# Two transformer blocks in one kernel: bias by VectorE, a reordered start and last output block, unread matmuls

### Which function is being tuned?

```python
def reference(...):
    # block 1, layer A: stick-breaking attention; then x += rms_norm(out); x += (p @ w_pp) * sigmoid(x @ w_pg)
    # block 1, layer B: latent attention with rope (mla_attention), same residual_update
    x = first_block(...)
    # block 2: half differential attention, half short convolution, then the feed-forward
    return second_block(x, ...)

def second_block(x, ...):                      # one layer
    hn = rms_norm_2(x, norm_mix_pre[l])
    q, k, v, gate_b, gate_c, hc = jnp.split(hn @ w_in[l], split_at, axis=-1)
    a = diff_attention(q, k, v, lam, rel_bias)      # (softmax(q1k1+bias) - lam*softmax(q2k2+bias)) v, 8 heads
    a = rms_norm_2(a, subln_gain[l], SUBLN_EPS) * (1.0 - lambda_init)
    c = gate_b * short_conv(gate_c * hc, conv_w[l])
    c = rms_norm_2(c, conv_norm_gain[l])
    mix = jnp.concatenate([a, c], axis=-1) @ w_out[l]
    x = x + rms_norm_2(mix, norm_mix_post[l])
    hn = rms_norm_2(x, norm_ffn_pre[l])
    f = (jax.nn.silu(hn @ w_gate[l]) * (hn @ w_up[l])) @ w_down[l]
    return x + rms_norm_2(f, norm_ffn_post[l])
```

### Which lines change?

Parts of it, in the order of the program:

- x is loaded in six pieces instead of four and two of the first product's chunks hold one tile of x each; x's third piece is fetched behind the first half chunk. The constants' load moves from ScalarE's queue to GpSimd's, behind the last piece of x. From the fifth tile on, ScalarE copies the transposed x.
- The last output projection has its blocks cut as `OUTB2`, the first two interleaved. Its last block (`solo`) has each tile in a bank as three products of 256 columns, is squared straight from PSUM, and the sums over the blocks before it are made inside it.
- In the third attention q is written backwards, and VectorE adds the bias (`c_bias`) in place of the `flip` products; ScalarE takes the square and copy of `c_pv`.
- The convolution's taps and its last products are separate units; the latent norm's high halves are a unit of their own; products inside `a_cum` and `b_scores` change order; two banks swap among the last projections of a layer.
- Matmuls whose result nobody reads: `idle` (11 at the start, 18 behind the sums of the last block) and `lead` (one ahead of the first product of nine groups). The earlier `lone` one goes.

```diff
-                for n_, (t0, nt) in enumerate(OUTB):
-                    g = Group(f"{name}{n_}", src, P * t0, nt, kts, xs, x, per=8 // nt, dst=dst[:, t0:t0 + nt, :])
-                    pl.dense(g)
+                gs = [Group(f"{name}{n_}", src, P * t0, nt, kts, xs, x, per=8 // nt, dst=dst[:, t0:t0 + nt, :],
+                            lead=n_ == 1, solo=(norm, t0 // 2) in APART) for n_, (t0, nt) in enumerate(blocks_of(norm))]
+                for n_, (t0, nt) in enumerate(blocks_of(norm)):
+                    g = gs[n_]
+                    if g.solo:
+                        pl.begin(g)
+                        while g.fed < len(g.kts) - g.per:
+                            pl.feed(g)
+                        do("ones_acc", norm, 6, bank=[6])()
+                        pl.rest(g)
...
+            pl.put("idle", 2, "first")
             do("gain0", bank=[7], frees=[(7, ("gain0",))])()
+            pl.put("idle", 3, "first")
             xfetch(0)()
+            pl.put("idle", 2, "first")
             xfetch(2)()
+            pl.put("idle", 4, "first")
             xgain(0)()
-            xfetch(4)()
+            pl.splits(1)
             xgain(2)()
+            pl.bg.append(task(xfetch(4)))
...
+                    if first and g.lead and j == 0 and t == 0:
+
+                        mm(ps[:, b, 0:S], C["ones"], C["cos"], True)
...
-                    if g.one:
+                    if g.solo:
+
+                        o = ps[:, b, 0:S]
+                        mm(o, wh, g.xs[:, k, 0:S], first and j == 0)
+                        mm(o, wh, g.xs[:, k, S:2 * S])
+                        m = mm(o, wl, g.xs[:, k, 0:S])
...
                     else:
-                        mm(ps[:, b, 0:S], C["ones"], ACC[:, 0, :], True)
-                        mm(ps[:, b, 0:S], C["ones"], ACC[:, 1, :])
-
+
+                        pe.wait_ge(at("sqhalf", norm))
+                        mm(ps[:, b, 0:S], C["ones"], SQ[:, 0, :])
                         pe.wait_ge(at("sq", norm, i))
-                        mm(ps[:, b, 0:S], C["ones"], SQ[:, 0, :])
                         mm(ps[:, b, 0:S], C["ones"], SQ[:, 1, :]).then_inc(*ev(summed_sq, ("ones", norm)))
-                elif kind == "lone":
-                    pe.wait_ge(at(*args[0]))
-                    mm(ps[:, 7, 0:S], C["ones"], C["cos"], True).then_inc(*ev(summed_sq, ("lone",)))
+                        idle(18, norm)
...
-                        mm(ps[:, b, 0:P], q[:, 0:P], k[:, 0:P], True)
-                        mm(ps[:, b, P:384], q[:, P:S], k)
-                        mm(ps[:, b, 0:P], C["flip"], RT[:, hd, P:S])
-                        m = mm(ps[:, b, P:384], C["flip"], RT[:, hd, :])
+
+                        mm(ps[:, b, 0:P], q[:, P:S], k[:, 0:P], True)
+                        m = mm(ps[:, b, P:384], q[:, 0:P], k)
...
+                elif kind == "c_bias":
+                    hd, = args
+                    dv.wait_ge(at("scores", "C", hd), at("in", "rt"))
+                    tt(ps[:, 6:8, 0:P], ps[:, 6:8, 0:P], bc(RT[:, hd, P:S]), ALU.add)
+                    tt(ps[:, 6:8, P:384], ps[:, 6:8, P:384], bc(RT[:, hd, :]), ALU.add).then_inc(*ev(dve_att))
```

More of the change, by code:

```diff
@@ L107 @@
     one: bool = False
+    back: bool = False
+    lead: bool = False
+    solo: bool = False
     slow: bool = False
     late: bool = False
+    ones: int = 0
     k0: int = 0
     war: tuple = ()
+    fed: int = 0
     banks: list = field(default_factory=list)
@@ L187, in feed @@
     def feed(self, g):
-        ci = len(g.chunks) * g.per
-        ks = g.kts[ci:ci + g.per]
+        ci = g.fed
+        ks = g.kts[ci:ci + (1 if ci < g.ones else g.per)]
+        g.fed += len(ks)
         w = g.nt * P
@@ L209, in rest @@
     def rest(self, g):
-        while len(g.chunks) * g.per < len(g.kts):
+        while g.fed < len(g.kts):
             self.feed(g)
@@ L334, in bc, with backwards, halves, goal @@
             return ap.unsqueeze(1).broadcast_to([P, n, ap.shape[-1]])
+        def backwards(ap):
+            dims = [list(d) for d in ap.ap]
+            step, n = dims[-1]
+            return bass.AP(ap.tensor, ap.offset + step * (n - 1), dims[:-1] + [[-step, n]])
+        def halves(ap):
+            return ap.rearrange("p (b n) -> p b n", b=2)
+        def goal(g, p):
+            if g.tmp:
+                return TMPG[g.tmp0 + p][:, :, :]
+            dst = g.dst[:, 2 * p:2 * p + g.width(p), :]
+            return backwards(dst) if g.back else dst
+        def blocks_of(norm):
+            return OUTB2 if norm == "mixpost" else OUTB
+        def apart_block(norm):
+            i = LASTSQ[norm]
+            return next(f"out2_{n_}" for n_, (t0, _) in enumerate(blocks_of(norm)) if t0 == 2 * i)
         def tiles(t, c):
@@ L433, in ordered @@
                 norm = "pre0" if j else ""
-                head(f"q{j}", 512 * j, qT[s], war, scale=P ** -0.5, norm=norm, late=not j)
+                head(f"q{j}", 512 * j, qT[s], war, scale=P ** -0.5, norm=norm, late=not j,
+                     ones=0 if j else 2)
                 head(f"k{j}", D + 512 * j, kT[s], war, norm=norm, late=not j)
@@ L447, in outproj @@
             def outproj(name, src, kts, xs, x, dst, norm):
-                for n_, (t0, nt) in enumerate(OUTB):
-                    g = Group(f"{name}{n_}", src, P * t0, nt, kts, xs, x, per=8 // nt, dst=dst[:, t0:t0 + nt, :])
-                    pl.dense(g)
+                gs = [Group(f"{name}{n_}", src, P * t0, nt, kts, xs, x, per=8 // nt, dst=dst[:, t0:t0 + nt, :],
[8 more added lines that the diff above has]
+                        pl.rest(g)
+                    elif norm != "mixpost" or n_ > 1:
+                        pl.dense(g)
+                    elif n_ == 0:
+                        pl.begin(g)
+                        pl.begin(gs[1])
+                        for _ in range(2):
+                            pl.feed(g)
+                            pl.feed(g)
+                            pl.feed(gs[1])
+                    if norm == "mixpost" and n_ < 2:
+                        pl.rest(g)
                     pl.evict(g)
@@ L455, in outproj @@
                             pl.put("addsq", norm, i)
-                        pl.put("tgain", norm, i)
+                        if (norm, i) not in APART:
+                            pl.put("tgain", norm, i)
             def residual(norm, war, made):
@@ L491, in tail @@
                 both(*units[0:2])()
-                pl.evict(pp(2, late[0:2]))
+                pl.evict(pp(2, late[0::3]))
                 units[2]()
-                pl.evict(pp(3, late[2:4]))
+                pl.evict(pp(3, late[1:3]))
                 pl.fg.append(task(*units[3:]))
                 gates = [Group(f"pg{l}_{m}", wpg, 512 * m, 4, K16, O, ("xs", l), dst=T[:, 4 * m:4 * m + 4, :],
-                               war=(("xres", norm, KD - 2),), slow=m < 2) for m in range(4)]
+                               war=(("xres", norm, KD - 2),), slow=m < 2, lead=m in (0, 2)) for m in range(4)]
                 def gated(m):
@@ L541, in latent @@
                 low = [do("lat_low", name, c, makes=[(name, c), (name, c + 1)]) for c in (0, 2)]
-                units += [both(do("lat_norm", name, 0), do("lat_norm", name, 2)), low[0], low[1]]
+                units += [both(do("lat_norm", name, 0), do("lat_norm", name, 2)),
+                          both(do("lat_high", name, 0), do("lat_high", name, 2)), low[0], low[1]]
                 pl.bg.append(task(*units))
@@ L639, in ordered @@
                 war = (("acc", "mixpre", 7),)
-                pl.evict(block2(f"qc{j}", 512 * j, dst=qT[j], scale=0.125, war=war))
+                pl.evict(block2(f"qc{j}", 512 * j, dst=qT[j], back=True, scale=0.125, war=war))
                 pl.evict(block2(f"kc{j}", 1024 + 512 * j, dst=kT[j], war=war))
@@ L766, in sq_source @@
                 out_ = {"post0": "out0_", "post1": "out1_", "mixpost": "out2_"}[norm]
-                return tiles(T, 2 * i), ("sum", f"{out_}{i // 2}", i % 2) if i < 6 else ("sum", f"{out_}{i - 3}", 0)
+                n_, t0 = next((n_, t0) for n_, (t0, nt) in enumerate(blocks_of(norm)) if t0 <= 2 * i < t0 + nt)
+                return tiles(T, 2 * i), ("sum", f"{out_}{n_}", i - t0 // 2)
             if norm == "kv":
@@ L790, in mm, with idle @@
                 return e.matmul(o, l, r, start=start, stop=True, skip_group_check=True)
+            def idle(n, when):
+                l, r = (TMPG[1][:, 0, 0:P], TMPG[1][:, 1, 0:P]) if when == "first" else (C["ones"], C["cos"][:, 0:P])
+                for _ in range(n):
+                    mm(ps[:, 6 if when == "first" else 7, S:384], l, r, True)
             def tr(o, i):
@@ L840, in chunk @@
                     end = j == js[-1] and t == g.nt - 1
-                    whole = last and j == js[-1] and (t % 2 == 1 or end)
-                    names = ([("full", name, t // 2)] if whole else []) + ([("used", i)] if end else [])
+                    whole = last and j == js[-1] and (g.solo or t % 2 == 1 or end)
```

(84 more changed lines are left out.)

67 lines of the change are left out of this document (32 added, 35 removed).

### What does the profiler show before the change?

How to read it: one execution, slowest core, us unless ns; L and a number is a source line. 1 busy time by engine, 2 the same in 40 slices (tenths; PEclk the granted TensorE clock), 3 DMA queues, 4 the chain that set the end, 5 groups by cost and what they waited for, 6 DMA issues and landing times.

```text
span 2257.3 us, 29264 instructions
## 1 busy us (share of the span) xinstructions
PE 2207.5 (98%) x12060; PEld 1884.6 (83%) x12060; DVE 1382.3 (61%) x1740; ACT 1156.2 (51%) x1510; POOL 8.9 (0%) x20
## 2 busy tenths in 40 slices
PE   7999999999999999999999999989999999999997
PEld 6888888888878888888887888878888888888886
DVE  6555545557777565577657686567556544565644
ACT  5455454555665555566544443556444444444543
POOL 0000000000000000000000000000000000000000
PEclk9999999999999999999999999999999999999999
DMA  6555555465556445565654545645656666666654
GB/s 218 170 166 162 185 163 181 145 193 187 180 159 182 136 128 162 177 187 178 197 166 142 157 150 163 190 142 177 193 180 196 192 194 193 188 186 196 202 179 151
DMA packets 228677, 394.57 MB, mean 175 GB/s; under 512 B 24921, under 2 KB 50146, under 8 KB 228416
## 3 DMA queue, kind: packets, MB, share of 16 engines
q1 hardware_dynamic: 227312, 389.40, 56.3%
q0 software_dynamic: 800, 2.45, 0.4%
q10 hardware_dynamic: 432, 0.85, 0.1%
HBM read 390.55 MB, written 2.11 MB: 174 GB/s over the span
## 4 chain that ended last, share of the span: by engine, by line
PE 77%; DVE 11%; DMA 6%; ACT 4%; issue 1%; SPq 0%; DVEq 0%; ACTq 0%
PE ps L790 77%; DVE WL L1253 4%; DMA RAW<-in_w_ple_gate 2%; ACT WH L1015 1%; DVE TMP L1253 1%; DVE xT L1253 1%; PE ps L794 1%; DMA RAW<-in_w_out_a 1%; DMA RAW<-in_w_out 1%; ACT T L1015 1%; ACT SQ L1015 1%; DVE T L1253 1%; DMA RAW<-in_w_dkv 1%; DVE ACC L1253 0%; DVE H L1256 0%
## 5 line engine op out<-in xcount | busy, mean ns | idle before, releaser
L1253 DVE TENSOR_TENSOR WL<-RAW,WH 128x1024 fp32r<-128x1024 f32 x734 | 890.1, 1222 | 495.7 <-ACT WH L1015 492.1
L1015 ACT ACTIVATE WH<-RAW 128x1024 fp32r<-128x1024 f32 x734 | 773.1, 1058 | 761.5 <-PE ps L790 316.1
L790 PE MATMUL ps<-H,WH 128*128 128x512 f32 x3152 | 1123.8, 400 | 10.1 <-DVE H L1256 4.8
L790 PE MATMUL ps<-H,WL 128*128 128x256 f32 x3152 | 884.8, 281 | 0.0
L790 PEld LDWEIGHTS ps<-H,WH 128*128 128x128 f32 x3152 | 593.8, 188 | 152.6 <-issue 5.7
L790 PEld LDWEIGHTS ps<-H,WL 128*128 128x128 f32 x3152 | 597.5, 190 | 1.3
L790 PE MATMUL ps<-O,WH 128*128 128x512 f32 x1344 | 477.7, 400 | 7.8 <-DVE WL L1253 3.2
L790 PE MATMUL ps<-O,WL 128*128 128x256 f32 x1344 | 376.1, 280 | 0.0
L790 PEld LDWEIGHTS ps<-O,WH 128*128 128x128 f32 x1344 | 252.7, 188 | 72.6 <-DVE WL L1253 6.3
L790 PEld LDWEIGHTS ps<-O,WL 128*128 128x128 f32 x1344 | 253.9, 189 | 0.3
L790 PE MATMUL ps<-WH,ACTS 128*128 128x512 f32 x704 | 218.3, 390 | 0.0
(11 more groups left out here) (206 smaller groups left out, 1381.2 us busy)
## 6 DMA issues: line engine op xcount, KB each, us to landing
RAW<-in_w_in_a SPq DMA_DIRECT2D x128, 512.0 KB, 4.0
RAW<-in_w_in SPq DMA_DIRECT2D x96, 512.0 KB, 3.9
RAW<-in_w_gate SPq DMA_DIRECT2D x88, 512.0 KB, 4.4
RAW<-in_w_up SPq DMA_DIRECT2D x88, 512.0 KB, 4.5
RAW<-in_w_down SPq DMA_DIRECT2D x88, 512.0 KB, 4.8
RAW<-in_w_ple_gate SPq DMA_DIRECT2D x64, 512.0 KB, 4.5
RAW<-in_w_in_b SPq DMA_DIRECT2D x40, 512.0 KB, 3.8
RAW<-in_w_out_a SPq DMA_DIRECT2D x32, 512.0 KB, 4.1
```

What stands on the lines that cost most here:

```text
L790: return e.matmul(o, l, r, start=start, stop=True, skip_group_check=True)
L1015: return e.activation(o, i, f, **kw)
L1253: return e.tensor_tensor(o, x, y, op)
```

### How fast was the old version?

| | |
|---|---|
| time, median of 3 | 2254.36 us (2251.59 to 2256.01) |
| the profiled execution, its own time | 2259.11 us |
| its span | 2257.3 us |
| TensorE busy | 2207.5 us (98%) |
| VectorE busy | 1382.3 us (61%) |
| ScalarE busy | 1156.2 us (51%) |
| share of the chain that ended last | PE 77%, DVE 11%, DMA 6%, ACT 4% |
| DMA | 394.57 MB, mean 175 GB/s |

### What did the forecast say?

TensorE, busy 98% of the span, was taken to bound the kernel. Terms 13.6 + 3 + 4.5 + 2.5 - 3.5 = 20 us took 2254 to 2234 us, range 2224 to 2244.

### What happened to the run time?

Faster: a run takes 1.4% less time than it did.

The kernel takes 2223.11 us after the change (median of four runs, 2220.94 to 2225.26) against 2254.33 us before: 31.2 us less, a ratio of 0.9863 with a 95% interval of 0.9847 to 0.9879. The forecast was 2234 us with a range of 2224 to 2244, so the direction held and the gain was half as large again as forecast.

A forecast was written before the change was run, and what follows sets the result against it.

The forecast's parts named there:

- The bias term: Third attention's eight heads: VectorE adds the bias instead of flip products, 1.7 us a head, 13.6 us off TensorE.
- The leading matmuls: Nine unread matmuls ahead of product groups, each behind its waits, cost about 0.4 us each: 3.5 us lost.
- The start: Kernel's beginning: smaller pieces of x and a one-tile first chunk bring the first product some 5 us earlier; 4.5 us counted.
- this give-back: Kernel's beginning: later pieces of x, queued behind weights, may take back part of some 5 us; 4.5 us counted.
- The end of the last output projection: Last output projection to feed-forward: squares from PSUM save 2.5 us; interleaved first two blocks and spread convolution save 2.5 us.
- the shorter chain: Last output block to feed-forward: squares straight from PSUM drop the copy, the addition and half the sums, 2.5 us less.
- the interleaved blocks and the spread convolution: Last output projection's first two blocks interleaved and the convolution spread: 2.5 us of waits saved.
- The clock in the pause: Before the feed-forward: unread matmuls may keep the fast clock, but a fast first chunk would wait for VectorE; 0.5 us gained.
- The way to lose: Third attention: the added VectorE step makes the stream wait 2.5 us and more per head, giving 2262 us; slower 0.02.

### Why the prediction missed its range

**What made the kernel 31.2 us faster.** The main cause is that the bias of the third attention left TensorE: with this part alone on the kernel before, it took 2239.1 us against 2256.6, 17.5 us less. At each of eight heads the score step fell from 3.12 to 0.86 us. TensorE was the engine that bounds the kernel (98% busy), so nearly all of these 8 x 2.26 = 18.1 us reached the end, while VectorE, at 75% in that stretch, took the addition without delaying the stream.

**The bias term was mis-sized.** The prediction counted the two flip rows, 1.7 us a head and 13.6 us in all, and took the query-key products as unchanged. Both halves of this are off. The second flip row held the stream up for 0.57 us, not 0.85, so the flips cost 1.42 us a head, 11.4 us in all. And the query-key products did change. Each half of the scores contracts 64 rows, one half on rows 0 to 63, the other on rows 64 to 127. Before, 128-row flips stood between them; without them the two halves run at the same time, 0.86 us in place of 1.70, another 6.7 us in all. With the products of both halves put side by side and the flips kept, the step fell from 3.12 to 2.09 us and the time to 0.9974 of the kernel before. So the term was 18.1 us, 4.5 more than forecast. The Trainium skill, in "TensorEngine Tiling (Array Packing)", Key Properties, says that tiles of the array work independently and that a change of the tiling mode drains TensorE. The trace agrees with both: eight 64-row passes in 0.86 us where four took 0.85, and 0.31 us from a row's last pass to the next row where 64 and 128 rows meet, against 0.22 us between flips.

**The leading matmuls were counted as a cost alone.** The prediction took nine of them, one unread matmul ahead of each of nine groups, at 0.4 us each, 3.5 us lost. Their own price was about right: 0.42 to 0.44 us at seven of the nine places, 0.8 and 1.4 us at two where a wait came with it. What it missed is that such a matmul changes the pace of the stream behind it. With one ahead of the feed-forward's second gate group, the 576 pairs behind took 199.68 us instead of 203.52. After the change without its leading matmuls took 2233.5 us instead of 2223.1, or 6.5 us more if each is compared with the kernel before in its own series. The kernel before had one such matmul already, ahead of the seventh gate group, and 3.8 us of that loss lie behind this place. So against the kernel before the nine are worth some 3 to 7 us by the times. By the traces it is 8 us: 4.0 in the first half of the feed-forward, and in the two first layers 4.0, which are gone when the leading matmuls are left out (1052.1 us in place of 1047.3, and 1051.3 before; between traces in which these layers were the same code this stretch varied from 1050.4 to 1053.0). Forecast were 3.5 us lost, so this step had the wrong sign, and it is the largest error of the sum. Why one unread matmul changes the pace stays open.

**The start was over-counted.** The forecast was 4.5 us. The first product does come 5.9 us earlier, at 9.86 us. But the next piece of x is queued behind a weight chunk, TensorE waits 2.35 us for it and runs at half clock for a while, and 2.05 us are lost later on the first eviction, behind a chain with a weight chunk that was 7 us on its way. By the 160th `WL` product 1.7 us are left. The kernel after with its old start took 2226.1 us against 2223.1, 1.6 us more by the ratios, which alone could not tell 1.7 from 4.5 us. The prediction named this give-back and priced it at half a microsecond.

**The end of the last output projection was about right.** Forecast were 2.5 us for the shorter chain and 2.5 us for the interleaved blocks and the spread convolution. The pause between the projection's last product and the feed-forward's first became 3.1 us shorter (9.39 to 6.25 us), and the whole stretch from the end of the convolution to the entry of the feed-forward 7.0 us. The interleaving, the convolution and the squares from PSUM were not run one by one, so their shares stay open.

**The clock in the pause was right.** The forecast gave 0.5 us to the 18 unread matmuls that bridge it, because the second chunk would wait for VectorE in either case. Taking the 18 out left the time where it was, 2224.4 us. The granted clock was 1.00 through the pause with them. Without them it was 0.50 behind the pause, and the first chunk's products took 0.63 us instead of 0.40, with no wait behind them where after has 1.67 us. By "TensorE: Matmul & The Clock Gate" of the Trainium skill, the table in Why this matters for your kernels, one should avoid idle gaps of TensorE so as not to lose throughput. The trace agrees that the gap lowers the clock and shows that here the throughput was not TensorE's to lose.

**The way to lose did not come about.** The longer chain of a head was to hold up the stream, for 2262 us; with the bias part alone TensorE was busy for 138.06 of 140 us in that stretch. (The forecast's own 2.5 us at each of eight heads make 20 us on top of 2234, which is 2254 us; 2262 takes 3.5 us a head.)

**Sum.** By stretches the traces show 20.5 us at the heads, 18.1 of them the score steps, 7.0 at the last output projection, 1.7 at the start and 8.0 elsewhere: 37.2 us between two profiled executions, of which that of before was 4.8 us above its median and that of after 1.2 us below. The medians are 31.2 us apart. The 8.0 us elsewhere go with the leading matmuls. Split latent norm, swapped banks and reordered mask products lie in the two first layers too; without the leading matmuls that stretch was no shorter than before, so they show no gain of their own, but they were not run apart. What misled the forecast most is thus the sign of the leading matmuls (3.5 us lost, some 3 to 8 us gained), then the size of the bias term (13.6 for 18.1 us), and the start (4.5 for 1.7 us) took part of both back.

### What carries over to other kernels?

Products that contract 64 rows are to be issued side by side when they use different rows; full-height products between them cost their overlap. Where an engine is "100% busy", count its instructions over a fixed stretch as well: only the count shows a stream that runs 1.8% slow, and one instruction more can change it. An earlier first product is worth only what the transfers behind it can keep up with, and a pause of TensorE is worth bridging only where TensorE, not the engine that feeds it, sets the next chunk.

### What did the runs show of the hardware?

- A steady stream of pairs (512 columns, then 256, each with its own weights) runs at 346.7 or at 353.4 ns a pair and keeps that pace for hundreds of pairs, at a granted clock of 1.00 in both. The fast pace alternates 345 and 348 ns, the slow one repeats 356, 346 and 358 ns. One unread 256-column float32 matmul (two passes) gave the fast pace at two places where none gave the slow one, and two in a row gave the slow one. Elsewhere the pace also changed without such a matmul. What in the chip holds the phase is not shown.
- By the Trainium skill, "TensorE: Matmul & The Clock Gate", Back-to-back issue gap, an isolated product takes N / 2.4 + 2.5 ns, an estimate of 325 ns for such a pair. Both paces measured here are above it, by 22 and 28 ns, and the measurement decides.
- 64-row float32 products on different rows of the array (rows 0 to 63 and 64 to 127, each into a PSUM bank of its own) overlap almost fully: 0.86 us for eight passes, 0.85 us for four, with starts 0.013 us apart.
- A change between 64-row and 128-row float32 passes costs some 0.09 us: 0.31 us from the last pass of one row to the next row, 0.22 us where the height stays.
